# New tables of turns for the expert gather in a two-layer diffusion step on one core

### What does this kernel compute?

```python
def peer_ffn(h, w_q, sub_keys, u_tab, v_tab):
    q = (xt @ w_q).reshape(n, PEER_HEADS, 2, PEER_QHALF)
    ...
    best_s, best_j = lax.top_k(cand_s.reshape(n, PEER_HEADS, -1), PEER_TOPK)
    ...
        a = jnp.einsum('tkd,td->tk', u_tab[e_blk], x_blk).astype(jnp.float32)
        w = (g_blk * jax.nn.gelu(a, approximate=False)).astype(x_blk.dtype)
        return jnp.einsum('tk,tkd->td', w, v_tab[e_blk])
```

### What does the change do?

The list of steps, the instructions and what they compute stay as they are. Three things change. The three tables of turns are replaced as a whole, so that the rows of the gather stand elsewhere between the steps on PE, ScalarE and VectorE. `SUMMED_BY_DVE` names other rows: 56 in place of 58 in block 0, and 48 as before in block 3; so two rows more are PE's. `ADDED_AFTER` is 2 in place of 1: VectorE adds a row two pairs after its dots instead of one.

```diff
 PLACES = {
     "pe": (
...
-        "0 0 0 0 0 0 0 0 0 0 0 0 0 0 0 0 0 0 0 0 0 0 0 0 0 0 0 0 0 0 0 0 0 0 0 0 0 0 0 0 0 0 0 0 0 1 0 0 0 0 0 0 0 0 0 0 "
+        "0 0 0 0 0 0 0 0 0 0 0 0 0 0 0 0 0 0 0 0 0 0 0 0 0 0 0 0 0 0 0 0 0 1 0 0 0 1 2 0 1 2 0 0 0 0 1 1 1 1 2 0 2 0 1 0 "
...
 SUMMED_BY_DVE = {
-    0: (1, 2, 3, 4, 5, 6, 7, 8, 9, 10, 11, 12, 13, 14, 15, 18, 19, 21, 23, 25, 27, 29, 30, 31, 33, 37, 39, 41, 43, 50,
-       51, 53, 57, 60, 65, 66, 67, 68, 69, 70, 71, 72, 73, 74, 76, 77, 78, 92, 93, 94, 95, 99, 106, 107, 109, 111, 117,
-       122),
-    3: (2, 3, 4, 5, 6, 7, 9, 10, 11, 14, 16, 17, 18, 19, 20, 21, 23, 25, 27, 29, 31, 33, 35, 39, 47, 49, 50, 51, 52, 53,
-       54, 55, 57, 59, 60, 64, 65, 76, 79, 81, 83, 84, 85, 87, 89, 91, 103, 127),
+    0: (1, 5, 7, 8, 9, 10, 11, 12, 13, 14, 15, 16, 17, 18, 19, 20, 22, 23, 24, 25, 26, 27, 28, 29, 31, 35, 39, 42, 43,
+       45, 46, 47, 50, 51, 53, 54, 57, 58, 60, 62, 63, 64, 65, 66, 67, 68, 70, 73, 84, 85, 86, 88, 89, 90, 92, 94),
+    3: (4, 6, 7, 8, 9, 10, 11, 12, 13, 15, 16, 17, 18, 19, 20, 21, 22, 27, 31, 37, 39, 40, 45, 50, 51, 53, 55, 57, 62,
+       63, 64, 66, 67, 69, 70, 71, 72, 77, 79, 85, 88, 89, 90, 91, 92, 93, 95, 127),
 }
...
-ADDED_AFTER = 1
+ADDED_AFTER = 2
```

### Where does the old version spend its time?

One profiled execution on the slowest core, in us unless ns is written; L12 is line 12 of the kernel. 1 busy time (PEld: TensorE's weight loads), 2 busy tenths in 40 slices (PEclk: granted clock), 3 DMA queues, 4 the chain that ended last, 5 costly groups with the idle time before them and its releaser, 6 DMA issues.

```text
span 2453.7 us, 22382 instructions
## 1 busy us (share of the span) xinstructions
PE 1958.4 (80%) x6922; PEld 1087.4 (44%) x6922; DVE 1635.3 (67%) x3513; ACT 836.6 (34%) x2564; POOL 899.4 (37%) x772
## 2 busy tenths in 40 slices
PE   7984989998639877788988788889986787787776
PEld 5672755674215422245543365557532232232222
DVE  0149878889993444654885675787999874644444
ACT  2422457332313222353332326542332332322222
POOL 0002445524403333343334431534354463343441
PEclk9995899999869999999999899999998999999999
DMA  9949999989939999999999996999999999999996
GB/s 397 421 176 405 372 421 421 417 335 406 395 149 396 422 421 422 421 394 408 414 421 408 422 390 260 372 420 401 417 402 415 422 417 422 417 423 421 421 422 290
DMA packets 141190, 956.70 MB, mean 390 GB/s; under 512 B 15760, under 2 KB 24080, under 8 KB 26768
## 3 DMA queue, kind: packets, MB, share of 16 engines
q0 software_dynamic: 110592, 805.36, 79.9%
q1 hardware_dynamic: 29472, 146.82, 15.1%
q10 hardware_dynamic: 1008, 3.11, 0.3%
HBM read 952.86 MB, written 2.36 MB: 389 GB/s over the span
## 4 chain that ended last, share of the span: by engine, by line
PE 33%; DMA 31%; DVE 25%; ACT 5%; issue 3%; POOL 1%; SPq 0%; DVEq 0%; ACTq 0%; POOLq 0%
DMA uv_rows<-in_peer_uv,experts 29%; PE acc L810 16%; PE pair L835 8%; DVE uv_rows L1374 8%; PE pair L845 2%; DVE arena L1291 2%; PE pair L875 2%; POOL uv_rows L703 1%; DMA wtiles<-in_w_in 1%; DVE top_i L1288 1%; DVE top_i L1297 1%; PE pair L734 1%; DVE picked L1327 1%; ACT arena L1002 1%; DVE arena L1325 1%
## 5 line engine op out<-in xcount | busy, mean ns | idle before, releaser
L810 PE MATMUL acc<-uv_rows,diag 128*128 128x512 f32 x2648 | 1256.7, 624 | 314.3 <-ACT diag L1036 301.1
L703 POOL DMA_INDIRECT uv_rows<-in_peer_uv,experts x768 | 899.2, 1171 | 1519.3 <-PE acc L810 1200.2
L1374 DVE CUSTOM_DVE_ANT_0 uv_rows<-uv_rows,h_tok 128x1024 f32<-128x1024 f32 x768 | 925.0, 1223 | 521.5 <-DMA uv_rows<-in_peer_uv,experts 517.3
L810 PEld LDWEIGHTS acc<-uv_rows,diag 128*128 128x128 f32 x2648 | 506.1, 198 | 1015.2 <-issue 538.3
L1023 ACT ACTIVATE gelu<-dots 128x2 f32<-128x2 f32 x384 | 78.1, 203 | 1042.4 <-DVE dots L1374 1041.3
L1036 ACT ACTIVATE diag<-consts,weight 128x128 f32<-128x128 f32 x662 | 227.5, 386 | 14.9 <-PE acc L810 14.5
L835 PE MATMUL pair<-wtiles,hT 128*128 128x256 f32 x912 | 210.2, 391 | 22.2 <-DMA wtiles<-in_w_in 11.0
L835 PEld LDWEIGHTS pair<-wtiles,hT 128*128 128x128 f32 x912 | 179.4, 197 | 59.4 <-issue 20.6
L1027 ACT ACTIVATE weight<-gelu,gates 128x1 f32<-128x1 f32 x768 | 184.2, 287 | 12.6
L845 PE MATMUL pair<-hT,wtiles 128*128 128x256 f32 (+1 forms) x928 | 165.9, 338 | 1.5 <-DMA sktiles<-in_sub_keys 1.5
L1360 DVE SCALAR_TENSOR_TENSOR dve_sum<-uv_rows,weight,dve_sum 128x1024 f32<-128x1024 f32 x104 | 133.5, 1284 | 45.8 <-ACT weight L1027 40.3
(11 more groups left out here) (116 smaller groups left out, 1329.4 us busy)
## 6 DMA issues: line engine op xcount, KB each, us to landing
wtiles<-in_peer_wq SPq DMA_DIRECT2D x29, 1024.0 KB, 9.1
wtiles<-in_w_mod SPq DMA_DIRECT2D x25, 1024.0 KB, 9.8
uv_rows<-in_w_mod SPq DMA_DIRECT2D x23, 1024.0 KB, 19.5
wtiles<-in_w_in SPq DMA_DIRECT2D x23, 1024.0 KB, 9.1
uv_rows<-in_peer_uv,experts POOLq DMA_INDIRECT x768, 16.7
wtiles<-in_w_out SPq DMA_DIRECT2D x12, 1024.0 KB, 12.1
uv_rows<-in_w_in SPq DMA_DIRECT2D x5, 1024.0 KB, 28.8
uv_rows<-in_w_out SPq DMA_DIRECT2D x4, 1024.0 KB, 13.3
```

Of the source, the lines that this page charges most:

```text
L703: pool.indirect_dma_start(out=uv_rows[:, slot, :, :].rearrange("p t d -> p (t d)"), out_offset=None, in_=i["peer_uv"], in_offset=bass.Indi ...
L810: last = nc.tensor.matmul(acc[:, half, :], diag[:, summed_before(n)[0] % DIAGS, :], uv_rows[:, slot, 1, half * 512:(half + 1) * 512], star ...
L1374: nc.vector.tensor_tensor_reduce(out=uv_rows[:, slot, 0, :], in0=uv_rows[:, slot, 0, :], in1=h_tok[:, q % 3, :], scale=1.0, scalar=0.0, op ...
```

### How fast was the old version?

| what | us |
|---|---|
| median of 3 runs | 2458.32 |
| lowest and highest of the runs | 2450.08 and 2469.28 |
| the profiled execution's own time | 2455.55 |
| its span, from the first to the last instruction | 2453.7 |

### What was predicted before the run?

The prediction took the stream of DMA transfers, at 422 GB/s, to bound the kernel, with gains only where it runs dry. 2455.55 - 39 (hole) - 18 (block 3), all else 0, gave 2398.6, rounded to 2399 us; range 2345 to 2440.

### Faster or slower?

The edit saved 2.7% of the run time.

The changed kernel takes 2390.15 us (median of 4 runs, 2386.74 to 2399.99) against 2456.45 us for the kernel before in the same comparison: 0.973 of it, with a 95% interval of 0.968 to 0.978, so 54 to 78 us less. Two later comparisons, on two chips, gave 0.9743 (0.9722 to 0.9764) and 0.9755 (0.9728 to 0.9783), some 62 us less. The forecast was 2399 us, 57 us less.

The account below looks back on a forecast made before the run.

Parts of the forecast that it names:

- The hole in the routing of block 2: Routing of block 2: 66 dots among its steps keep the gathers running; gain 39 us, bounds 28 and 43.
- costs nothing: Mix 2 after the longer routing of block 2: its delay is taken up by the stretch 840 to 1020 us.
- some 40: Sign of right at the end of block 1: it ends some 40 us earlier though the routing lasts longer.
- Block 3: Block 3 with mix 3: 329 us become about 311 as sums move into the attention; gain 18 us, bounds 0 and 38.
- the 20 us left for waits: Block 3 with mix 3: of 38 us, 20 stay as waits because PE cannot be busy without a break.
- Block 0: Block 0 with mix 1: most of a 14.1 us hole goes, against more sums on PE later; 0, bounds -15 and +15.
- the sign of wrong that names a slice under 350: Blocks 0 or 3: a new slice under 350 GB/s, with POOL waiting for L1360 well over 72 us, or turns that don't fit.
- The later addition: VectorE's additions a pair later, with two rows more for PE: no gain, at most 4 us lost.
- the rival's price: Blocks 0 and 3: ten slots too short for the later addition, 128 us more, 2545 us in all; chance 0.09.
- The rest: Blocks 4 and 5, the end after the last dot, and up to 180 us: 0; 740 to 1390 us left as is.
- both loaded blocks reach the transfers' pace: Rival for blocks 0 and 3: the turns fit so well that only about 25 us stay lost; 2352 us, chance 0.13.
- only the hole is won: Rival: block 2's routing gains 39 us, block 0 loses 15 and block 3 another 5; 2437 us, chance 0.15.

Follow-up runs that it names:

- the one case tried here: The changed kernel with 11 sums on TensorE and one pair of weights on ScalarE moved ahead, in the attention of mix 1 and routing of block 4: 2397.89 us.

### Why was the prediction right?

**The hole in the routing of block 2: 39 us forecast, 41 measured** (38 to 45, with mix 2's turns). The mechanism is shown from both sides, by filling the hole alone and by opening it again. In the changed kernel's own trace the loss there falls by 39 us, and by row 388 some 36 us are won since row 0. The 66 dots of rows 149 to 214 stand in 662 to 836 us, 174 us against the 164 that their transfers were put at:

```profile
662.00:836.00 174.00, 133.67 (x292) 55.88 (x291) 146.50 (x390) 55.06 (x185) 78.98 (x68) 0.90 1.00 413
```

The loss left in 631 to 836 us is 205 x (1 - 412/422) = 4.9 us, 4.6 forecast. Two signs failed: VectorE is busy 146.50 of 174 us, 84% and not over 90%, and POOL's longest wait there is 12.0 us, not under 10. Both fit transfers as the bound, at 413 GB/s: the one group of waits that the view lists for VectorE in that stretch is for rows (sum, times, longest):

```profile
DVE uv_rows L1373 <- DMA uv_rows<-in_peer_uv,experts: 24.0, 21, 1.9
```

One sentence of this step was wrong: that the delay of mix 2 "costs nothing" and that its attention is "as good as the same". Six rows' difference at one step looked small; with the old turns there, 17 us of the 41 are lost again. The gain was of the right size because the change had moved those turns as well, which the prediction had not priced; that much of it is luck. And row 256, the first of block 2, is issued 34 us sooner since row 0, where the prediction's sign had "some 40".

**Block 3: 18 us forecast, 24 measured** (18 to 30; 20 by rows 388 to 512, 19 by the losses). The 329 us became 312, 311 forecast. PE's sums in the two pieces, answering to the earlier trace rows:

```profile
1428.00:1543.00 115.00, 54.98 (x116) 21.55 (x116) 0.94 0.98 402
1543.00:1740.00 197.00, 84.37 (x180) 34.84 (x180) 0.97 0.98 398
```

116 / 4 = 29 sums of 1.90 us and 180 / 4 = 45 of 1.87 us, as counted. Own work and sums make PE busy 102.80 and 181.15 us, and it is idle for 12 and 16; the 20 us left for waits came out as 115 - 107 + 197 - 184 = 21. The prediction chose those 20 us out of 38 without working them out, so the count of the work was right and the share of the waits was in part luck.

**Block 0: 0 forecast, between -2 and +7 measured.** One reading was wrong: no "107 dots" stood in the routing of block 1. By the table of turns 107 is the row that VectorE had come to, and from the first to the fifth `top` it had 3 dots before (rows 104 to 106) and has 20 now (99 to 118). That the hole closes follows all the more. The bound was one hole for or against; what came was one hole for another, 14.1 us and 14.0. The lowest slice of block 0 was 363 in the profile after and 335 in the second one of the same kernel, and it was a sum of PE that POOL waited for there, not an addition. So the sign of wrong that names a slice under 350 came true in one of the changed kernel's three profiles, by the turn of one sum that stood behind steps of the attention, and not by the ring.

**The later addition: 0 forecast, 0 to 10 us slower alone.** The ring of ten slots is not too short by anything near the rival's price. Its 128 us were worked out as if no turn had slack; what is shown is POOL's waits for additions going from 72 to 127 us and the time from 2453 to 2458. Taking away the 40 us that VectorE waited for weights won nothing, which fits that they lay beside transfers.

**The rest: 0.** From row 512 to the last the gathers take 634 us in both, and from the last dot (2371.0 us) to the store it is 14.2 us as in the earlier trace rows:

```profile
2385.17 0.33 SPq L673 DMA_DIRECT2D out_y_sample<-x_tok  x1
```

The other rivals: that both loaded blocks reach the transfers' pace fell in block 0 (28.9 us still lost) and in block 3 (115 x (1 - 402/422) + 197 x (1 - 398/422) = 16.7 us); that only the hole is won fell with block 3 alone. The gain forecast, 57 us, was some 6 us short of the 63 measured. All of that is within the intervals of the single pieces; the term furthest off is block 3, 18 against 24, where the trace gives 17 to 20. In the trace itself 55 us are won since the first gather and 56 by the losses; the rest of the profiles' 65 us is the later start of before.

### What carries over to other kernels?

Where a stream of transfers bounds the kernel, price a change by the time in which the stream runs dry, stretch by stretch, and count what each engine must do in a stretch against the transfers in it: that gave both pieces within 6 us here. A hole that is filled brings the rows of the next stage forward, so look at that stage's turns too, or part of the gain is lost there. Where the chain of engines is the bound (an attention between sums), a wait that is taken out can come back a few steps later, as in the one case tried here; measure such a move by the rows behind it, not by the wait.

### What was not expected?

The first gather comes anywhere between 167.5 and 177.8 us in 14 profiles, though the work ahead of it is the same; and three executions of the changed kernel had won 31.9, 32.4 and 40.3 us at row 265. Two profiles alone therefore tell a difference in one stretch to no better than some 8 us. And a wait of 40 us that an edit removes entirely, at an instruction that 104 rows pass, was worth nothing: 5 us more, if anything.
